# Moving slot and gate work ahead of an expert loop, and the shared sum behind it

### Which function is being tuned?

```python
def _moe(u, w_router, router_bias, w_gate, w_up, w_down, ws_gate, ws_up, ws_down):
    ...
    _, top_e = lax.top_k(jnp.where(e_mask, sel_scores, -jnp.inf), TOP_K)
    w = jnp.take_along_axis(scores, top_e, axis=1)
    w = w / jnp.sum(w, -1, keepdims=True) * ROUTED_SCALE
    gates = jnp.zeros((T, N_EXPERTS), jnp.float32).at[jnp.arange(T)[:, None], top_e].set(w)
    ...
    def expert_block(args):
        xb, gb = args
        h = jax.nn.silu(jnp.einsum('td,edf->tef', xb, w_gate)) * jnp.einsum('td,edf->tef', xb, w_up)
        return jnp.einsum('tef,efd->td', h * gb[:, :, None], w_down)
    ...
    shared = (jax.nn.silu(t @ ws_gate) * (t @ ws_up)) @ ws_down
    return (routed + shared).reshape(B, S, D)

        y = _moe(u, ...)
        x = _layernorm(DEEPNORM_ALPHA * x + (1.0 + g2[:, None]) * y, ln2_g[l], ln2_b[l])
```

### What was edited?

Slots and gates of tiles 0 and 1 are made ahead of the loop, between operations of VectorE that wait for other engines; those of tiles 2 and 3 in period 0. The sum `acc * mods + ALPHA * x1` leaves the first four periods (ScalarE's scaling and GpSimd's two passes are gone) and is made by VectorE behind the loop, with two operations a tile.

```diff
@@ pool_tail
             for u in range(UNROLL):
                 expert(0, u)
-
-                pool.wait_ge(y2_left, VIRT)
-                pool.wait_ge(y2_right, VIRT)
-                pool.wait_ge(x1_scaled, u + 1)
-                pool.tensor_tensor(acc[:, u, :], acc[:, u, :], mods[:, 3, :], ALU.mult).then_inc(sum_scaled, 1)
-                pool.wait_ge(sum_scaled, u + 1)
-                pool.tensor_tensor(acc[:, u, :], acc[:, u, :], x1[:, u, :], ALU.add).then_inc(sum_ready, 1)
@@ act_tail
             for u in range(UNROLL):
                 expert(0, u)
-                act.activation(x1[:, u, :], x1[:, u, :], ACT.Copy, scale=ALPHA).then_inc(x1_scaled, 1)
@@ dve_tail
             turned_low(2, 2)
+            output_slots((0,))
             rows_low(0)
             turned_low(3, 3)
+            output_slots((1,))
             n_steps = steps(dve)
@@ dve_tail, expert
                     turned_low(i + (VIRT + u - 1), u - 1)
+                if isinstance(i, int) and u == 0:
+                    output_slots((2, 3))
                 gate_times_up(i + (VIRT + u), u)
@@ dve_tail
             for u in range(UNROLL):
                 expert(0, u)
-                output_slots((u,))
@@ dve_tail, behind the loop
+            dve.wait_ge(y2_left, VIRT)
+            dve.wait_ge(y2_right, VIRT)
+            for t in range(NT):
+                seq(dve.tensor_tensor(acc[:, t, :], acc[:, t, :], mods[:, 3, :], ALU.mult))
+                dve.scalar_tensor_tensor(out=acc[:, t, :], in0=x1[:, t, :], scalar=ALPHA, in1=acc[:, t, :],
+                                         op0=ALU.mult, op1=ALU.add).then_inc(sum_ready, 1)
             dve.wait_ge(sum_ready, NT)
             dve.wait_ge(ln_loaded, 64)
```

More of the change, by code:

```diff
@@ L372, in build @@
         y2_right = sem("y2_right")
-        x1_scaled = sem("x1_scaled")
-        sum_scaled = sem("sum_scaled")
         sum_ready = sem("sum_ready")
```

### Where does the old version spend its time?

How to read it: one execution, slowest core, us unless ns; L and a number is a source line. 1 busy time by engine, 2 the same in 40 slices (tenths; PEclk the granted TensorE clock), 3 DMA queues, 4 the chain that set the end, 5 groups by cost and what they waited for, 6 DMA issues and landing times.

```text
span 1266.1 us, 14684 instructions
## 1 busy us (share of the span) xinstructions
PE 1157.4 (91%) x4752; PEld 755.7 (60%) x4754; DVE 923.4 (73%) x1378; ACT 476.1 (38%) x621; POOL 253.5 (20%) x129
## 2 busy tenths in 40 slices
PE   2799999987999998789999999999999999999395
PEld 2453446655554486557777777777777767777232
DVE  4578975765534685898888888888888888888317
ACT  0223312225640022344444444444444444444211
POOL 0000000000000000562222233322222222223370
PEclk9799999997999999899999999999999999999697
DMA  9990354105211064489999999999999999995492
GB/s 353 368 395 18 85 83 117 67 21 193 86 50 67 33 249 162 175 302 358 381 384 379 386 382 385 378 375 381 387 382 380 378 372 383 381 396 201 155 407 104
DMA packets 77527, 333.55 MB, mean 263 GB/s; under 512 B 14600, under 2 KB 16520, under 8 KB 52536
## 3 DMA queue, kind: packets, MB, share of 16 engines
q1 hardware_dynamic: 58104, 291.05, 61.5%
q0 software_dynamic: 14112, 33.58, 7.0%
q10 hardware_dynamic: 5280, 8.53, 2.1%
HBM read 310.56 MB, written 40.39 MB: 277 GB/s over the span
## 4 chain that ended last, share of the span: by engine, by line
PE 81%; DVE 7%; DMA 4%; another core or an unknown queue 2%; ACT 2%; issue 2%; SPq 1%; ACTq 0%; POOL 0%; DVEq 0%; POOLq 0%
PE ps L702 17%; PE ps L729 14%; PE ps L707 13%; PE ps L1416 9%; PE ps L1424 5%; PE ps L1623 4%; PE ps L757 4%; PE ps L1487 2%; PE ps L767 2%; PE ps L1593 2%; PE ps L1444 1%; DMA ring<-in_w_ada 1%; PE ps L715 1%; DMA ring<-in_w_in 1%
## 5 line engine op out<-in xcount | busy, mean ns | idle before, releaser
L531 POOL DMA_INDIRECT xg<-u_rows,idx x66 | 189.5, 2871 | 489.1 <-DVE idx L979 486.3
L702 PE MATMUL ps<-wx,xT 128*128 128x512 f32 x512 | 235.5, 603 | 0.2 <-DVE xT L855 0.2
L850 DVE TENSOR_TENSOR gu_lo<-wx,gu_hi 128x2048 fp32r<-128x2048 f32 x64 | 149.2, 2332 | 60.3 <-ACT gu_hi L589 60.3
L845 DVE TENSOR_TENSOR wd_lo<-wx,wd_hi 128x2048 fp32r<-128x2048 f32 x65 | 148.6, 2285 | 2.8 <-ACT wd_hi L1374 2.2
L702 PEld LDWEIGHTS ps<-wx,xT 128*128 128x128 f32 x512 | 92.1, 190 | 92.1 <-issue 91.8
L602 ACT ACTIVATE hs<-ps 128x256 f32<-128x256 f32 x68 | 26.1, 383 | 301.4 <-PE ps L707 280.7
L582 ACT ACTIVATE wd_hi<-wx 128x2048 fp32r<-128x2048 f32 x64 | 122.4, 1913 | 40.6 <-PE ps L729 40.6
L729 PE MATMUL ps<-wd_hi,hT_hi 128*128 128x512 f32 x272 | 114.6, 421 | 20.8 <-DVE hT_lo L864 20.8
L707 PE MATMUL ps<-gu_hi,xT_hi 128*128 128x512 f32 x256 | 126.2, 493 | 0.4 <-DVE gu_lo L850 0.4
L589 ACT ACTIVATE gu_hi<-wx 128x2048 fp32r<-128x2048 f32 x64 | 122.1, 1907 | 0.0
L1416 PE MATMUL ps<-uT,ring 128*128 128x512 f32 x272 | 119.9, 601 | 0.0
(11 more groups left out here) (288 smaller groups left out, 1799.8 us busy)
## 6 DMA issues: line engine op xcount, KB each, us to landing
wx<-in_w_gate SPq DMA_DIRECT2D x64, 1024.0 KB, 7.6
wx<-in_w_up SPq DMA_DIRECT2D x64, 1024.0 KB, 10.6
wx<-in_w_down SPq DMA_DIRECT2D x64, 1024.0 KB, 8.8
expert_rows<-yrow SPq DMA_DIRECT2D x64, 512.0 KB
ring<-in_w_ada SPq DMA_DIRECT2D x7, 2048.0 KB, 13.9
ring<-in_w_in SPq DMA_DIRECT2D x6, 2048.0 KB, 15.9
vg<-in_w_ada SPq DMA_DIRECT2D x2, 2048.0 KB, 13.0
fk<-in_w_ada SPq DMA_DIRECT2D x2, 2048.0 KB, 14.8
```

The source lines that it names most:

```text
L531: pool.indirect_dma_start(out=xg[:, buf, :], out_offset=None, in_=u2_d[:, :], in_offset=bass.IndirectOffsetOnAxis(ap=idx[:, col:col + 1], ...
L702: pe.matmul(bank, xT_raw[:, j - J3, :], raw[:, :, j, :], start=(j == J3), stop=False)
L845: dve.tensor_tensor(wd_lo[s][:], w, wd_hi[:].bitcast(F32), ALU.subtract).then_inc(wd_ready, 1)
L850: dve.tensor_tensor(gu_lo[s][:, :, 0:J3, :], gate_up_weights(s)[:, :, 0:J3, :], gu_hi[:].bitcast(F32), ALU.subtract).then_inc(gu_lo_ready, 1)
```

### How long did it take before?

| what | value |
|---|---|
| time, median of 3 (lowest to highest) | 1260.34 us (1259.99 to 1260.82) |
| the profiled execution: its time, its span | 1267.87 us, 1266.1 us |
| busy: TensorE, VectorE, ScalarE, GpSimd | 1157.4, 923.4, 476.1, 253.5 us |
| TensorE in the loop's first 66.3 us (503.5 to 569.8) | busy 53.99 us, granted clock 0.92 |
| VectorE's two waits right ahead of the loop (before 498.62 and before 503.63) | 4.01, 3.20 us |
| VectorE L961, first tile and fourth; L850 at 527.14 and at 540.69 | 2.11 and 0.89 us; 3.58 and 2.29 us |
| GpSimd's multiply (L555) and add (L557), each x4 in 514.3 to 560.4 | median 2910 and 3623 ns |
| VectorE, 128x1024: multiply of two tiles (L1071), scaled add (L1051) | 1217 and 1285 ns |
| GpSimd's gathers behind the loop (L576), x32 from 1192.22 | 990 ns each, one every 1.29 us |

### What happened to the run time?

Faster: a run takes 1.0% less time than it did.

Five executions of each kernel gave a median of 1246.64 us (1244.01 to 1255.26) after the change and 1259.99 us (1256.37 to 1260.82) before: ratio 0.9895, 95% interval 0.986 to 0.993, so 13.4 us faster. In the pair of profiles the span went from 1266.1 to 1253.5 us.

A forecast was written before the change was run, and what follows sets the result against it. TensorE was taken to bound regular periods at 10.28 us, with VectorE's work and GpSimd's passes lengthening the first five. A gain of 16.5 us less 2 us at the end gave -14.5 us, 1245.8 us, range 1242.5 to 1249.5.

The forecast's parts named there:

- The gain of 16.5 us: First five periods of the expert loop: 17.2 us saved at TensorE's pace, less some 0.7 us pushing period 1.
- The strongest doubt: Expert loop: transfers hold it, early gain becomes waits for weights, end pays 2.5 us: 1262.8 us; slower got 0.03.
- The 2 us for the end: Behind the loop: VectorE's added 10.1 us hide in an 11.28 us wait, but disturb GpSimd's gathers; 2 us charged.

### Why was the prediction right, and where its end was not?

**The outcome.** The kernel went from 1259.99 to 1246.64 us, 13.4 us faster. The main cause is that the first five periods of the expert loop shrank from 66.28 to 49.88 us, 16.4 us, because VectorE had been their bound and is no longer: before, TensorE was busy in 53.97 of these 66.28 us, after in 49.26 of 49.88. The prediction was 1245.8 us, a gain of 14.5 us: 16.5 us gained in these periods and 2 us lost at the end.

**The gain of 16.5 us was right in size and in its parts.** It was put together as a period 0 of 8.0 us without a down projection, four periods at TensorE's 10.28 us, and 0.7 us because the slots of two tiles need more than the wait of 5.78 us they are put into. Measured: period 0 took 8.13 us, period 1 10.93, which is 0.66 over the regular 10.27, and the next three take 10.27 us each.

**Both causes were needed.** With the slots moved alone the stretch took 58.71 us (7.6 saved) and the kernel 1252.06 us against 1259.76; with the sums moved alone it took 55.42 us (10.9 saved) and the kernel 1254.06 us. GpSimd's two passes a tile were the larger part there, though GpSimd itself was never the bound: with them, the same 69 operations of VectorE took 57.73 us, without them 46.89. (ScalarE's four scalings left together with the passes; their own share wasn't separated.) The Trainium skill, "SBUF — State Buffer", section "Who interferes with whom", says that a VectorE instruction with two SBUF inputs contends with a GpSimd instruction that reads SBUF. The same section of the Trainium skill calls contention on the ports they share an exclusive lock. The traces agree with both: weight subtractions of 2.29 us took up to 4.52 us beside a GpSimd pass, and that one ended 2.15 us after the pass it had met. With the slots moved the passes stretched other operations in their stead.

**The gain lasted.** The strongest doubt was that transfers hold the loop, since their share is 0.99. They don't: from period 5 to VectorE's work on the last expert's row products it took 616.44 us before and 616.48 after, with TensorE busy in all of 100 us mid loop at a DMA share of 0.99. So a share near 1 did not mean here that TensorE waited for a transfer.

**The 2 us for the end were wrong in the mechanism, and too small.** The prediction said that VectorE's eight operations, hidden in its own wait, would disturb GpSimd's first gathers. From the last row products to the end the kernel takes 75.4 us; the old code there took 71.9, in the kernel with only the slots moved. So the end lost 3.5 us. The first gather did come 3.1 us later (9.03 us after the last row products instead of 5.91). But with these operations left out it came after 9.3 us all the same, and with tiny memsets in the place of GpSimd's passes, the sums still at the end, after 5.9. So it was not VectorE: a transfer of instructions, absent there before, fell between the loop's end and the gather once GpSimd's program was shorter. That the instructions are GpSimd's own is inferred, from its being the engine held up and from the lengthening of its program that took the transfer away; the trace doesn't name their engine. From the last row products to the end the kernel takes 75.4 us with it and 72.6 without, so it costs 2.8 us. VectorE's operations themselves cost little: 0.5 us, by leaving them out, or 0.7 us, by 72.6 against the 71.9 us of the kernel with only the slots moved.

The sum by stages is then 16.4 gained and 3.5 lost, 12.9 us, and 13.4 were measured. That the 2 us charged came within 1.5 us of the loss is partly luck: the mechanism they stood for cost 0.5 to 0.7 us, and the rest was one that the prediction didn't have.

**What stays open.** Whether the kernel with the memsets is faster in time wasn't resolved: 1248.32 against 1247.92 us of the kernel after the change, in executions spread over 13 and 10 us. The costs at the end are from one profile of each kernel (two of the kernel after the change). Much of the spread can come from ahead of the loop: two profiles of the same kernel have 500.28 and 511.77 us up to period 0, at a granted clock of 1.00 and 0.92 between 100 and 200 us. So a difference of two profiled spans (12.6 us here) holds things that are not the change: beside the 16.4 us won in the first periods, 8.2 us lost ahead of the loop and 4.4 us won at the end. The latter is no gain: with before's code at the end, the kernel with the slots moved alone took 71.9 us there, not 79.8.

### What carries over to other kernels?

A GpSimd pass over SBUF that nobody waits for can still cost the bound engine time; here eight passes, some 26 us of GpSimd, cost VectorE 10.8 to 12.3 us. Compare VectorE's busy time for the same operations with and without it. Work of no urgency belongs into waits that are long enough by the trace, and what doesn't fit there is best put where the engine waits anyway behind the loop. When an engine's first instruction after a loop comes late with all its waits met, look for an instruction transfer in that stretch before blaming another engine.

### What did the runs show of the hardware?

A shorter program can make a later stretch slower. Taking eight operations and their waits out of GpSimd's list, 600 us earlier, moved the time at which an instruction transfer is made: with one ahead of the gather the chain shows 3.5 to 3.9 us of "issue" there, without it 0.77. The number of such transfers hardly changes (14 or 15 on that queue in every kernel). Between 440 and 610 us the three kernels with the early gather (before, the one with the slots moved alone, and the one with memsets in the place of GpSimd's passes) have six of them, the four with the late one five, and from 610 to 1170 us none has any: the sixth is not added but comes 600 us later, where the gather stands behind it. Why the shorter list puts it there no run shows; the padding shows that the list's length decides.

A gather that GpSimd issues while VectorE works on two SBUF inputs ends 0.86 us after that operation, in both forms seen (multiply, and scaled add), if its usual 0.99 us would have ended sooner. In the kernel with the memsets, VectorE and then GpSimd:

```profile
1175.62 1.21 DVE L1049 TENSOR_TENSOR acc<-acc,vg 128x1024 f32<-128x1024 f32 x1
```

```profile
1175.73 1.96 POOL L576 DMA_INDIRECT wx<-expert_rows,slot8i  x1 [0.30 <-issue]
```

The multiply ends at 1176.83, the gather at 1177.69. In the kernel after the change, the multiply at 1186.52 ends at 1187.74 and the gather that began at 1187.16 at 1188.61, 0.87 us later. This is the contention that the prediction charged. It is real but small: of the first four gathers it lengthened two in the kernel with the memsets, by 0.08 and 0.97 us, and one in the kernel after the change, by 0.46.
